# Moving the sample states, the pooling and the norm sums of a hybrid decoder layer under its input products, and chaining the mixer end by thirds

### Which function is being tuned?

```python
h = rmsnorm(x, g_mix[l]); proj = h @ w_in[l]                  # q | f | i | g | u, 512 columns each
logf = log(lb + (1 - lb) * sigmoid(f)); kk = (1 - lb) * sigmoid(-f); qq = silu(q)
S_t = exp(logf_t) * S_{t-1} + kk_t (outer) i_t;  o_t = S_t^T qq_t   # 4 heads; samples start from state_hgrn
o = o * rsqrt(mean(o * o) + EPS) * hgrn_norm;  y_a = o * sigmoid(g)
pooled = trailing_mean(u, window 2/4/8/16 by group) - u       # samples prepend state_pool (15 rows)
y_b = (pooled @ pool_mix[g]) * pool_scale                     # 4 groups of 128
x = x + concat(y_a, y_b) @ w_out
x = x + cross_attend(rmsnorm(x, g_cross), mem_k, mem_v, w_q, w_o)
x = x + (silu(a) * b) @ w_ffn_out;  final rmsnorm
# outputs: y_prompt, y_sample, the new hgrn, pool and memory states
```

### What was edited?

The w_in stripes come in another order: f, i, then q in qfi, and u, then g in gu. The sample states are loaded in qfi into tiles of their own, scaled by GpSimd, and updated in place by VectorE between chunks of stripes 8 to 10. `spread_v` is one matmul with a selecting matrix over a split value row instead of four f32 matmuls. The state reads write a 32-partition group of the output for each head, in gu's first stripe. Pooling, means and two thirds of the sums of squares run within gu; the mixer end works by thirds of the columns, and the last mix stands behind the first chunk of the out product. ScalarE's split of the first `co` stripe moves behind the second attention pair, and the loads of `co` go ahead of the first sample values.

```diff
...
-MIX_BANKS = (6, 7, 0, 1, 2)
-OSUM_BANKS = (0, 3)
+MIX_BANKS = (4, 5, 6, 7)
+OSUM_BANKS = ((4, 5, 6, 7), (4, 5, 6, 7), (0, 1, 2, 3))
...
+                w, off = t["w_in"], (4 * P if j < 4 else -8 * P)
+            elif name == "gu":
+                w, off = t["w_in"], (16 * P if j < 2 else 8 * P)
...
+                        if i == 2:
+                            for b in range(NS):
+                                sp.dma_start(st[b][:, :, :],
+                                             t["state_hgrn"][b].rearrange("h k v -> k h v")).then_inc(old_in[b], 16)
                             sp.dma_start(past[0:NS * PAST, :],
                                          t["state_pool"].rearrange("b r c -> (b r) c")).then_inc(past_in, 16)
...
+                        if n == 1:
+                            for b in range(NS):
+                                sp.wait_ge(new_made, b + 1)
+                                sp.dma_start(t["hgrn_sample"][b].rearrange("h k v -> k h v"),
+                                             st[b][:, :, :]).then_inc(new_out[b % 4], 16)
...
+                    load_stripe(ph["co"], 0, 0)
+                    load_stripe(ph["co"], 0, 1)
                     for s in range(2):
                         load_values(0, s)
-                    load_stripe(ph["co"], 0, 0)
-                    load_stripe(ph["co"], 0, 1)
...
+            def sample_states():
+                pool.wait_ge(fs_made, 1)
+                for b in range(NS):
+                    pool.wait_ge(old_in[b], X_LOADS + (32 if b in (0, 7) else 16))
+                    pool.tensor_tensor(st[b][:, :, :], st[b][:, :, :], fs[:, :, b:b + 1].to_broadcast([P, H, P]),
+                                       ALU.mult).then_inc(old_scaled, 1)
...
+                            gain_stripe(p, i, s)
+                        if i == 3:
+                            sample_states()
+                        if i == 4:
+                            sample_v()
+                elif p.name == "gu":
+                    gain_stripe(p, 0, 0)
+                    for n in range(p.stripes):
+                        v_copy(n // 2, n % 2)
+                        if n + 1 < p.stripes:
+                            gain_stripe(p, (n + 1) // 2, (n + 1) % 2)
+                        if 1 <= n <= H:
+                            pooling(n - 1)
...
+            def squares(c):
+                act.wait_ge(o_out, (4, 7, PAIRS + 1)[c])
+                act.wait_ge(iv_made, (3, 6, PAIRS)[c])
+                if c == 2:
+                    act.wait_ge(os_made, 2)
+                act.activation(i_[:, :, cols(c)], q_[:, :, cols(c)], ACT.Square).then_inc(osq_made, 1)
+            def factors(c):
+                for h in range(H):
+                    act.wait_ge(osum, H * c + h + 1)
+                    act.activation(i_[:, h, cols(c)], bank[OSUM_BANKS[c][h]][:, 0:CH], ACT.Ln, scale=1.0 / P,
+                                   bias=eps[:, 0:1]).then_inc(rn_made, 1)
+                act.wait_ge(rn_made, 5 * c + H)
+                act.activation(i_[:, :, cols(c)], i_[:, :, cols(c)], ACT.Exp, scale=-0.5).then_inc(rn_made, 1)
...
+            for n in range(PAIRS):
+                split_next(p, n // 2, n % 2, n >= 6)
+                if n in (4, 7):
+                    factors(n // 7)
+                kv_read(n // 2, n % 2)
+                if n in (3, 6):
+                    squares(n // 6)
+                if n + 1 < PAIRS:
+                    gates((n + 1) // 2, (n + 1) % 2)
+                if 1 <= n <= H:
+                    u_rows(n - 1)
+            act.wait_ge(evac, p.done + 7 * NC)
+            act.activation(g_[:, 0:3, :], g_[:, 0:3, :], ACT.Sigmoid).then_inc(g_act, 1)
+            act.wait_ge(evac, p.done + 7 * NC + 2)
+            act.activation(g_[:, 3, 0:2 * CH], g_[:, 3, 0:2 * CH], ACT.Sigmoid).then_inc(g_act, 1)
...
+                round_a(0)
+                act.wait_ge(evac, ph["gu"].done + 8 * NC)
+                act.activation(g_[:, 3, 2 * CH:T], g_[:, 3, 2 * CH:T], ACT.Sigmoid).then_inc(g_act, 1)
                 act.preload_act_table_set(LN_EXP)
+                squares(2)
+                round_b(0)
                 factors(2)
+                round_b(1)
...
-                    split_next(p, i, 1, i == p.stripes // 2 - 1)
+                    if i < 7:
+                        split_next(p, i, 1, False)
...
                         sample_softmax()
+                        split_next(ph["kv"], 7, 1, True)
...
+            def sample_state(b):
+                dve.wait_ge(old_scaled, b + 1)
+                dve.wait_ge(v_wide, b + 1)
+                for h in range(H):
+                    last = dve.scalar_tensor_tensor(st[b][:, h, :], bank[6 + b % 2][:, h * P:(h + 1) * P],
+                                                    f_[:, h, TP + b:TP + b + 1], st[b][:, h, :], ALU.mult, ALU.add)
+                last.then_inc(new_made, 1)
...
+                    if (m, c) == (6, 2):
+                        dve.wait_ge(k_act, 1 + H)
+                        dve.tensor_scalar(fs[:, :, :], f_[:, :, TP:T], -1.0, 1.0, ALU.mult, ALU.add).then_inc(fs_made, 1)
+                    if (m, c) == (8, 1):
+                        sample_rows()
+                    if (m, c) == (8, 2):
+                        past_sums()
+                    if (m, c) in ((9, 0), (9, 1), (9, 2), (10, 0)):
+                        b = 2 * (3 * (m - 9) + c)
+                        sample_state(b)
+                        sample_state(b + 1)
...
+                if n == 7:
+                    scale(1)
+                plain_evac(p, i, s, 2, dst[:, 2 * CH:T])
+                if n == 7:
+                    gate(1)
+                outputs(i, s)
+                state(i, s, 1)
+                if n + 1 < PAIRS:
+                    weigh((n + 1) // 2, (n + 1) % 2)
+                if 1 <= n <= H:
+                    means(n - 1)
+                    sample_mean(n - 1)
+                if n == 5:
+                    scale(0)
...
+                rest_b(0)
+                scale(2)
+                rest_b(1)
...
+            def turn_v():
+                pe.wait_ge(vd_made, 2)
+                for h in range(H):
+                    last = pe.matmul(bank[3][0:64, h * P:(h + 1) * P], vdup[:, h, :], ident[:, :], start=True, stop=True)
+                last.then_inc(v_turned, 1)
+            def turn_past():
+                pe.wait_ge(past_in, 16)
+                for g in range(H):
+                    last = pe.transpose(bank[4][:, g * 120:(g + 1) * 120], past[0:120, g * P:(g + 1) * P],
+                                        ident[0:120, 0:120])
+                last.then_inc(past_turned, 1)
+            def spread_v(b):
+                pe.wait_ge(vn_made, 1)
+                pe.wait_ge(sel_made, 1)
+                if b >= 2:
+                    pe.wait_ge(new_made, b - 1)
+                pe.matmul(bank[6 + b % 2][:, :], sel[:, b:b + 1].to_broadcast([64, P]), vn[:, :], start=True,
+                          stop=True).then_inc(v_wide, 1)
+            for m in range(8, 12):
+                for c in range(NC):
+                    chunk(ph["qfi"], m // 2, m % 2, c, x_hi, x_lo)
+                    if (m, c) == (8, 0):
+                        turn_v()
+                    if (m, c) == (8, 1):
+                        turn_past()
+                    if (m, c) in ((9, 0), (9, 1), (9, 2), (10, 0)):
+                        b = 2 * (3 * (m - 9) + c)
+                        spread_v(b)
+                        spread_v(b + 1)
...
+            def sample_reads():
+                pe.wait_ge(qz_made, 2)
+                pe.wait_ge(new_made, NS)
+                for b in range(NS):
+                    for h in range(H):
+                        last = pe.matmul(bank[5][32 * h:32 * h + 32, 0:P], qz[:, h, b, :], st[b][:, h, :],
+                                         start=(b == 0), stop=(b == NS - 1))
+                last.then_inc(os_done, 1)
...
+            for n in range(PAIRS):
+                i, s = n // 2, n % 2
+                chunk(ph["gu"], i, s, 0, x_hi, x_lo)
+                if n == 0:
+                    sample_reads()
+                if n in (4, 7):
+                    square_sums(n // 7)
+                    pe.wait_ge(rn_made, 5 * (n // 7) + 1)
+                if n >= 2:
+                    pe.wait_ge(utok_made, min(n - 1, H))
+                turn(i, s)
+                if n == 0:
+                    turn_sample_outputs()
+                chunk(ph["gu"], i, s, 1, x_hi, x_lo)
+                if n == 0:
+                    pe.wait_ge(os_made, 2)
+                if n in (4, 7):
+                    pe.wait_ge(rn_made, 5 * (n // 7) + H)
+                scores(i, s)
+                if 1 <= n <= H:
+                    turn_u(n - 1)
+                chunk(ph["gu"], i, s, 2, x_hi, x_lo)
+                reads(i, s)
...
+            def mix(c):
+                for g in range(H):
+                    if c:
```

(202 more changed lines are left out.)

333 lines of the change are left out of this document (114 added, 219 removed).

### What did one profiled run look like?

One profiled execution on the slowest core, in us unless ns is written; L12 is line 12 of the kernel. 1 busy time (PEld: TensorE's weight loads), 2 busy tenths in 40 slices (PEclk: granted clock), 3 DMA queues, 4 the chain that ended last, 5 costly groups with the idle time before them and its releaser, 6 DMA issues.

```text
span 1549.3 us, 24672 instructions
## 1 busy us (share of the span) xinstructions
PE 1504.4 (97%) x9751; PEld 1465.4 (95%) x9751; DVE 765.6 (49%) x1293; ACT 328.0 (21%) x482; POOL 361.3 (23%) x324
## 2 busy tenths in 40 slices
PE   7999999979999998999999999999999999999998
PEld 6999999949999987779999999999999999999998
DVE  5222666597754276548854454334445422344424
ACT  4023333371020133420121111001111100111111
POOL 2111211154542063005531110001111000111063
PEclk8999999999999998999999999999999999999999
DMA  5111100321151267131111111111111111112113
GB/s 164 42 54 41 42 27 27 81 82 42 41 149 55 68 192 230 64 114 42 54 42 52 43 51 44 41 54 41 45 49 44 51 42 55 41 41 68 34 48 110
DMA packets 155009, 100.98 MB, mean 65 GB/s; under 512 B 9508, under 2 KB 147748, under 8 KB 154947
## 3 DMA queue, kind: packets, MB, share of 16 engines
q1 hardware_dynamic: 154955, 100.24, 21.5%
HBM read 91.50 MB, written 8.96 MB: 65 GB/s over the span
## 4 chain that ended last, share of the span: by engine, by line
PE 84%; DVE 3%; ACT 1%; issue 1%; DMA 0%; DVEq 0%; POOL 0%; SPq 0%; ACTq 0%; POOLq 0%
PE pm L1610 25%; PE pm L1612 24%; PE pm L1611 24%; PE pm L1893 2%; PE pm L1820 2%; PE pm L1918 1%; DVE ssc L1409 1%; PE pm L1679 1%; PE pm L1691 1%; PE pm L1881 1%; PE pm L1717 0%; PE pm L1693 0%; PE pm L1676 0%; DVE vc L1405 0%; PE pm L1983 0%
## 5 line engine op out<-in xcount | busy, mean ns | idle before, releaser
L1610 PE MATMUL pm<-x_hi,w_hi 128*128 128x344 f32 x1728 | 556.1, 322 | 0.2 <-DVE proj L1144 0.2
L1612 PE MATMUL pm<-x_hi,w_lo 128*128 128x344 f32 x1728 | 552.1, 320 | 0.0
L1611 PE MATMUL pm<-x_lo,w_hi 128*128 128x344 f32 x1728 | 552.0, 319 | 0.0
L1610 PEld LDWEIGHTS pm<-x_hi,w_hi 128*128 128x128 f32 x1728 | 324.9, 188 | 1.7 <-issue 0.5
L1611 PEld LDWEIGHTS pm<-x_lo,w_hi 128*128 128x128 f32 x1728 | 324.8, 188 | 0.2
L1612 PEld LDWEIGHTS pm<-x_hi,w_lo 128*128 128x128 f32 x1728 | 325.0, 188 | 0.0
L792 ACT ACTIVATE w_hi<-raw 128x1024 fp32r<-128x1024 f32 x120 | 127.2, 1060 | 855.7 <-PE pm L1612 762.9
L644 POOL TENSOR_TENSOR raw<-raw,gains 128x1024 f32<-128x1024 f32 x72 | 137.9, 1917 | 717.6 <-DMA raw<-in_w_ffn_in 563.6
L1610 PE MATMUL pm<-s_hi,w_hi 128*128 128x344 f32 x528 | 168.9, 320 | 0.0
L1612 PE MATMUL pm<-s_hi,w_lo 128*128 128x344 f32 x528 | 168.7, 319 | 0.0
L1611 PE MATMUL pm<-s_lo,w_hi 128*128 128x344 f32 x528 | 168.5, 319 | 0.0
(11 more groups left out here) (261 smaller groups left out, 1969.0 us busy)
## 6 DMA issues: line engine op xcount, KB each, us to landing
raw<-in_w_ffn_in SPq DMA_DIRECT2D x44, 512.0 KB, 3.9
raw<-in_w_in SPq DMA_DIRECT2D x20, 512.0 KB, 3.8
vc<-in_cache_mem_v SPq DMA_DIRECT2D x16, 512.0 KB, 4.3
raw<-in_w_ffn_out SPq DMA_DIRECT2D x16, 512.0 KB, 3.9
xt<-in_x_prompt SPq DMA_DIRECT2D x8, 512.0 KB, 6.0
raw<-in_w_out SPq DMA_DIRECT2D x8, 512.0 KB, 3.9
raw<-in_w_cq SPq DMA_DIRECT2D x8, 512.0 KB, 3.9
vc<-in_cache_mem_k SPq DMA_DIRECT2D x8, 512.0 KB, 5.3
```

The costliest lines, as they stand in the source:

```text
L1610: pe.matmul(out, w_hi[s][:, k, :], hi[:, k, x0:x0 + cols], start=(k == 0), stop=False)
L1611: pe.matmul(out, w_hi[s][:, k, :], lo[:, k, x0:x0 + cols], start=False, stop=False)
L1612: last = pe.matmul(out, w_lo[s][:, k, :], hi[:, k, x0:x0 + cols], start=False, stop=(k == kb - 1))
```

### How long did it take before?

| | |
|---|---|
| time, median of 3 runs | 1553.25 us (1553.2 to 1553.38) |
| the profiled execution | 1551.01 us, span 1549.3 us |
| busy, share of the span | PE 97%, VectorE 49%, ScalarE 21%, GpSimd 23% |
| 302 to 352 us: the mixer end | no product runs |
| 320 to 340 us | PE busy 14.92 us of 20, granted clock 0.91 |
| 600 to 620 us: from kv to attention | PE busy 14.59 us of 20, granted clock 0.74 |
| first turn of gu, TensorE waits for VectorE | 2.8 us, once |
| one gain multiplication of a stripe on GpSimd, 128x1024 | 1.917 us |
| all DMA, mean over the span | 65 GB/s |

### What happened to the run time?

Run time went down by 1.2%.

The changed kernel takes 1533.47 us (median of 4 runs, 1532.75 to 1533.96) against 1553.22 us before: a ratio of 0.9876, with an interval of 0.9858 to 0.9893, which is 1.2% faster and clear of the noise. The profiled execution has a span of 1531.4 us, 17.9 us less.

The account below looks back on a forecast made before the run. The prediction took TensorE to bound the kernel almost everywhere, with gains where it runs no products. Its terms, 5 + 7 + 2.8 + 3 + 3 - 4 = 16.8 us, gave 1536.5 us, range 1527 to 1545.

Parts of the forecast that it names:

- Moving alone does not win the price of the work: Small matmuls moved from the mixer end under gu, where TensorE is full: sums of squares, reads and mixes cost the same.
- The spreads, 5 us less: Mixer end: 9.0 us of spreads become eight selecting matmuls, 2.9 us, plus about 1 us to turn value rows; 5 us less.
- The reads, half of 6 us: State reads take 8.4 us, about 2 if the four column groups overlap; half the gain is counted, 3 us.
- The waits of the mixer end, 7 us less: Between gu and out, about 12 us of waits leave; the chain by thirds still waits some 5 us, so 7 less.
- the price of new waits in gu: Inside gu, new waits on ScalarE and VectorE were to cost some 2 us.
- The wait of 2.8 us at gu's first turn, to be hidden by the reads: Start of gu: reads put in front of its first turn were to hide its 2.8 us wait.
- The end of kv, 3 us: ScalarE no longer splits a late stripe before the memory values, so about 3 of 4.3 us go.
- The late gain of stripe 8, 2 us: Eight state scalings on GpSimd, about 1 us each, stand before stripe 8's gain and delay it about 2 us.
- VectorE overfull in gu, the way to a slower kernel: Means, state updates and scaling overfill VectorE; each of gu's eight stripes stretches 3 us, giving 1560 us; slower had chance 0.04.

### Why was the prediction right in its sum, and where its steps missed?

The main cause: TensorE, which ends this kernel nearly everywhere, got less to do and waited less in two places. At the end of kv the order of two loads took away a wait of 4 us and 3.3 us of low clock behind it (7.2 us by the traces; with both edits there undone the kernel took 1539.86 us, 6.4 more). In the mixer 11.3 us went: 4.9 us by the four column groups of the reads (with the reads in one group the kernel took 1537.93 us, 4.5 more), 2.5 us by the cheaper spreads (with the old spreads in the new place it took 1535.51 us, 2.0 more), and 3.9 us, the rest, by what moving does to TensorE's waits, less what the new place costs. These waits fell from 17.0 to 11.7 us. No run separates that rest by itself. Such differences of time are good to about 1.4 us: in three sets of runs the kernel before gave medians of 1551.83 to 1553.22.

- **Moving alone does not win the price of the work.** It was said that the sums, reads and mixes cost the same under gu, where TensorE is full. That held: the stretch between gu and out fell by 37.5 us, and 26.2 us came back in the stages around it. The sums of squares, for one, kept TensorE busy for 9.4 us before and 8.6 us after.
- **The spreads, 5 us less.** Eight selecting matmuls were to stand in for the 9.0 us of the old spreads. The direction held, the size did not: with the old spreads in the new place the kernel lost 2.0 us, 2.5 by the trace. The term took the old price in the old place (some 9 us), where nothing stands between the spreads but other short matmuls and waits; under the products the same 64 passes take 7.1 us. It also left out that the product behind each new pair starts 0.2 us later. The Trainium skill, "TensorEngine Tiling (Array Packing)", section Key Properties, says that a change of tiling mode drains TensorE. The trace agrees as far as it goes: behind the matmuls on 64 rows (the spreads) or 64 columns (the turn) the first product takes 0.36 us, behind the 128x128 ones 0.16; no run changes the mode alone.
- **The reads, half of 6 us.** They were counted at 3 us because it was open whether four groups of 32 columns overlap. They do: the 64 passes take 3.6 us, and 8.48 us in one group. At equal clock the groups are four times as fast (32 passes in 0.86 us against 51 in 5.5), so by this rate all 64 would take about 1.7 us at the full clock, near the 2 us that were thought possible; but the reads stand behind a wait of 2.6 us and run at a granted clock of 0.54. The Trainium skill, "TensorEngine Tiling (Array Packing)", says in the same section that different tiles can load weights and multiply in parallel; the trace agrees, with these numbers.
- **The waits of the mixer end, 7 us less.** The stretch itself lost 10.5 us of waits (14.2 before, 3.3 and 0.4 after). What replaced them inside gu was not 2 us but 3.1 us, with a low clock behind the longest. The step that was short is the price of new waits in gu: taking either of its two causes away, by two levels of pooling left out or by the first norm sums two stripes later, gave 5.7 and 4.9 us of time.
- **The wait of 2.8 us at gu's first turn, to be hidden by the reads.** This step failed. The wait is 2.6 us where it was 2.8, and now stands ahead of the reads, which need the sample queries. VectorE writes these behind the first decays in its order of work, and the decays wait for ScalarE: the last silu ends at 171.7 us, a table load follows until 173.0, and VectorE's copy of the queries comes only at 176.2. The filler had the same late source as the work that it was to cover. The low clock behind the wait is there in both traces: before it fell on the turn (granted 0.51 from 168.2 to 171.4 us), now it falls on the reads.
- **The end of kv, 3 us.** The mechanism was right, the size half of what it was. Only the wait was counted (4.3 to about 1). The low clock behind it was in the profile of before, 0.74 from 600 to 620 us, and was left out; it is worth 3.3 us. With the order of the loads changed the granted clock there is 1.00. Of the two edits there, the order of the loads suffices: with the split alone put back the kernel took 1532.73 us.
- **The late gain of stripe 8, 2 us.** It was right: eight state scalings of 8.1 us together hold the gain back, and TensorE waits 2.3 us for that stripe's weights.
- **VectorE overfull in gu, the way to a slower kernel.** It was said that each of gu's eight stripes could stretch by 3 us. One did in earnest. There ScalarE's factors make VectorE's scan late, and the scan and a subtraction run into GpSimd's additions and last 2.68 and 2.87 us instead of about 1.2 and 0.68. The stripe takes 24.7 us, its neighbours 17.9 and 17.8, and 2.3 us of the difference are the sums of squares in it. The Trainium skill, "SBUF — State Buffer", section SBUF: two separate sides, says that a VectorE operation with two SBUF inputs and a GpSimd operation that reads SBUF share a pair of ports, which the first to start holds for its whole instruction. The subtraction agrees with that: it ended 0.55 us behind GpSimd's addition, close to its own length of 0.68.

By the two traces the terms come out as 2.5 (spreads) + 10.5 (waits of the stretch) + 0.1 (first turn) + 7.2 (end of kv) + 4.9 (reads) - 2.3 (stripe 8) - about 5 (gu's long stripe), some 18 us, beside 17.9 between the spans and 19.8 between the medians. The forecast sum of 16.8 came near because the errors stood on both sides, and that is luck: the spreads and the first turn gave 5.2 us less than was said, the waits of the stretch, the end of kv and the reads 9.6 us more, and gu and stripe 8 took 3.3 us more.

### What carries over to other kernels?

Work that is moved under a full engine keeps its price there: count it again in its new place, and look for gain in what makes it cheaper (here column groups) and in waits that vanish, with the low clock behind them. Before small work is put ahead of a wait to fill it, follow its own inputs: if they come from the same late source, the wait only moves. When two groups of matmuls are compared, look at the granted clock of both first: 3.6 against 8.48 us looked like a factor of 2.4 and was one of 4 at equal clock. Two delays that each fit under the products may not fit together in one stripe; spread them over stripes, as the sums moved two stripes on show with 4.9 us.

### What was not expected of the hardware?

- A wait of 2.6 us in gu cost as much again by the clock: from 262 to 272 us the granted clock was 0.67, a mix of the two levels 1.2 and 2.4 GHz, and it was 1.00 where the longest wait was 0.5 or 0.9 us. The wait of 4.2 us at the end of kv, in the kernel with both edits there undone, did the same (0.57 from 598 to 610 us). A wait of 2.3 us was followed by either: in stripe 8 of the changed kernel by 1.00 (119.4 to 123.4 us), in that other kernel by 0.67 (118.8 to 123.9 us). The Trainium skill, "TensorE: Matmul & The Clock Gate", Part 1, says that the gate lets through half or all of the clock pulses by how busy TensorE has been; the windows with 0.67 and 0.57 behind the two longest of these waits, and 1.00 where it waited little, agree; the two outcomes behind the same wait of 2.3 us show that the length of a wait alone does not settle it.
- A prefix scan on VectorE suffers from GpSimd's additions as well as the subtraction does: 2.68 and 2.47 us beside them in two stripes, about 1.2 in most others. Which one starts first counts: in gu's third stripe the scan began 0.2 us ahead of an addition and kept its 1.21 us, and the addition took 2.69 us instead of 1.89.
- Matmuls of f32 with 32 stationary columns, 128 rows deep, run four at a time in four groups: at the full clock 32 passes in 0.86 us against 51 in 5.5 us in one group.
